# First output chunks of a linear stage computed side by side, input by input, in a two-block transformer kernel on one core

## The chip, the cores and the metric

The kernel runs on one core of a Trainium2 chip. The metric is the device time of one execution in microseconds (us). Before the change the median of three runs is 2328.15 us (2327.82 to 2341.34).

## What is computed

The reference sends 256 tokens of width 1024 (and 256 context tokens) through two blocks. The first block has two layers, each a mixer and a convolutional feed-forward network with modulation and layer norms around them; the second has two attention layers with RMS norms. Cut to the lines that the change touches:

```python
# first block: mLSTM mixer, then feed-forward, then latent attention, then feed-forward
x = _layer_norm(ALPHA * x + gate * (_head_rms_norm(hsum, norm_g) @ w_out), g, b)     # stage mo
h = _modulate(x, shift, scale)
gate, up = jnp.split(h @ w_in, 2, axis=-1)                                           # stage fi
y = (jax.nn.silu(_dwconv(gate, conv_w, conv_b)) * up) @ w_out                        # stage fo
ckv, k_rope = jnp.split(h @ w_dkv, [A_KVLORA], axis=-1)                              # stage dkv
y = attend(q, k, v) @ w_out                                                          # stage ao
# second block
h = _rmsnorm(x, norm_g[layer])
proj = jnp.einsum('bsd,de->bse', h, w_in)                                            # stages eg, eu, ... and okv, okk, ...
x = x + jnp.einsum('bse,ed->bsd', y, w_out[layer])                                   # stage eo
```

All of it is float32 in and out; each product is made of three matmuls of split operands (high times high, high times low, low times high).

## The kernel before

Everything is written out by hand for five engines that meet at semaphores; each engine's instructions run in the order in which its functions issue them. The linear stages run one after another on PE.

**Weights.** A stage's weight matrix is cut into output chunks of 128 columns and each chunk into blocks of up to 8 inputs (a block is 128 x 1024 numbers). Blocks are numbered through the whole kernel in the order in which PE takes them (`Weights.add`, L135). SP loads them into four raw buffers (`sp_weights`, L352). ACT rounds a block into one of four high buffers (`split_hi`, L331, its ACTIVATE on L340), DVE subtracts that from the raw block into one of four low buffers (`split_lo`, L342, its TENSOR_TENSOR on L349) and raises `w_split`. `split_hi` of block n waits until block n-4 is used up (`w_used`, raised by PE after a block's last matmul). ACT and DVE call both helpers in fixed places of their order: while chunk m runs, `act_fm` (L395) splits up to three blocks ahead of the one in use and `dve_fm` (L409) up to two (`AHEAD` is 3: blocks below n+3). So when a stage begins, the low parts of its first two blocks are there, the high part of the third, and DVE comes to the third and fourth in its `dve_fm` of the stage.

**A linear stage.** `pe_fm` (L371) takes chunk after chunk: open a PSUM bank, wait for the block's `w_split`, then for each of its inputs kk three matmuls (L382, L383, L384). During chunk 0 it waits for each input of the stage to be made (`ready(kk)`). `act_fm` and `dve_fm` split ahead and copy finished chunks out (`evac`). Seven PSUM banks go round.

**Around the stages.** The inputs of fi, dkv come out of a layer norm and a modulation: `act_layer_norm`, `dve_layer_norm` (L1218, L1233: centre, squares, root, spread), then `dve_modulate`, `act_modulate`, `pool_modulate` (L599 to L640) make the eight inputs one by one, each with a high and a low part (L638, L605). Those of eg and okv come from `dve_normed` and `act_normed` (L1753, L1766; low part on L1759). Those of mo, ao and eo are the last things made by the mixers before. After each chunk of mo, ao and fo, `pe_residual` (L1190) has PE add the chunk before into a running mean (`pe_mean`, L1181, matmul on L1185), which waits until DVE has copied that chunk out (L1202). After each chunk of eo PE sums squares of the chunk before (`pe_squares`, L866, L872), for which DVE adds the chunk into XB (L2465) and ACT squares it (L879). In fi, ACT takes the first convolution tap of a gate chunk (L1279), then splits on, and DVE takes the other two taps (L689, L692).

| stage | inputs (K) | chunks | width N | first (after the change) |
|---|---|---|---|---|
| mo | 16 | 8 | 512 | 2 |
| fi of layer 0 | 8 | 44 | 512 | 4 |
| dkv, then dq | 8 | 3, then 3 | 512, then 256 | 3 (dq unchanged) |
| ao | 8 | 8 | 256 | 4 |
| fi of layer 1 | 8 | 44 | 256 | 4 |
| eg, then eu | 8 | 4, then 4 | 256 | 4 (eu unchanged) |
| eo | 8 | 8 | 256 | 4 |
| okv, then okk | 8 | 2, then 6 | 256 | 2 (okk unchanged) |

Of the kernel before, what the change touches and what calls it, by code (L numbers as in the profile page):

```python
# [10 lines left out]
ALU = mybir.AluOpType  # L11
# [184 lines left out]
def program(nc, I, out):  # L196
    with ExitStack() as ctx:
# [210 lines left out]

        def dve_fm(e, st, chunks, evac, after=None, beside=0):  # L409

            for m in range(len(chunks)):
                for n in wts.span[st, m]:
                    split_lo(e, n + AHEAD)
                    dve_side.step(sum(inside(k, wts.blocks[n][2], beside) for k in range(8)) if beside else 0)
                if evac:
                    e.wait_ge(s["w_used"], wts.end((st, m)))
                    evac(m, held((st, m)))
                if beside:
                    dve_side.step()
                if after:  # L420
                    after(m)
# [767 lines left out]

        def pe_residual(e, i, st, w, K, hi, lo, t, N, ready=None):  # L1190
            pe_fm(e, st, w, K, cols(0, 8), hi, lo, N, ready=ready,
                  after=lambda m: pe_mean(e, i, st, t, m - 1, N) if m else None)
            pe_mean(e, i, st, t, KD - 1, N)

        def dve_residual(e, i, st, l, part, parts, dst, src):
            def evac(m, ps):
                if m == 0:
                    e.wait_ge(s["x_alpha"], i + 1)
                o = parts[0][1].start
                for n, (j, sl) in enumerate(parts):  # L1200
                    v = slice(sl.start - o, sl.stop - o)
                    t = e.scalar_tensor_tensor(out=dst[:, m, v], in0=ps[:, v], scalar=mod(l, part, m, j), in1=src[:, m, sl],  # L1202
                                               op0=ALU.mult, op1=ALU.add)
                empties(t, (st, m))
            dve_fm(e, st, cols(0, 8), evac)

# [10 lines left out]

        def act_layer_norm(e, i, N, dim, t, sq, mu, rs):  # L1218
# [13 lines left out]

        def dve_layer_norm(e, i, N, dim, t, mu):  # L1233
# [17 lines left out]
        def pe_ffn(e, l, N, hi, lo, uh, ul, t):  # L1251
            pe_fm(e, ("fi", l), I["ffn_w_in"][l], 8, FCOLS, lambda k: hi[:, k, :], lambda k: lo[:, k, :], N,
                  ready=pe_modulated(e, 2 * l + 1))
            pe_residual(e, 2 * l + 1, ("fo", l), I["ffn_w_out"][l], KF, lambda k: uh[:, k, :], lambda k: ul[:, k, :], t, N,
                        ready=lambda k: e.wait_ge(s["ff_lo"], KF * l + k + 1))
# [276 lines left out]
        def pe_first(e):  # L1532
# [7 lines left out]
            for t in range(1, ntile):  # L1540
# [23 lines left out]
        def act_first(e):  # L1564
# [15 lines left out]
            act_fm(e, "mo", cols(0, 8), None)  # L1580
            act_layer_norm(e, 0, TT, D, TX, SQ1, MU[:], RS[:])
# [4 lines left out]
            act_layer_norm(e, 1, TT, D, TX, SQ1, MU[:], RS[:])  # L1586
            act_modulate(e, 2, TT, Hh, tmpM, ("dkv", 0), make=lambda c: act_layer_norm_out(
# [15 lines left out]
        def dve_first(e):  # L1603
# [711 lines left out]
        def pe_second(e):  # L2315
# [126 lines left out]
        def dve_second(e):  # L2442
# [4 lines left out]
            def conv_in(m, ps):  # L2447
# [105 lines left out]
```

## Time and profile before

| what | value |
|---|---|
| median of three runs | 2328.15 us (2327.82 to 2341.34) |
| the profiled execution, whole | 2336.51 us |
| its span, first to last instruction | 2334.8 us |
| mean granted clock of TensorE | 0.916 |
| PE busy | 2115.9 us, 91% of the span |
| DVE, ACT, POOL busy | 1097.5, 916.1, 184.3 us |
| share of the chain that ended last | PE 81%, DVE 10%, ACT 4%, DMA 3%, issue 2% |

Times below count from the span's start. A granted clock of 1.00 is 2.4 GHz and of 0.50 is 1.2 GHz. A "boundary" is the moment at which the first matmul behind a chunk could be issued.

### The profile page before, as it was taken

How to read it: one execution, taken by the hardware profiler on the slowest of the kernel's cores; microseconds unless marked ns; L12 is line 12 of the kernel's file. 1: busy time of each engine (PE TensorE's matmuls, PEld its weight loads, DVE VectorE, ACT ScalarE, POOL GpSimd, SP SyncE). 2: the span in 40 equal slices, each digit the busy share in tenths (PEclk: the TensorE clock that was granted, in tenths of full speed). 3: DMA queues.
4: the chain of work that ended last, by engine and by line, in shares of the span. 5: the costliest groups of instructions: out<-in, count | busy, mean ns of one | idle time of the engine just before them, and what ended most of it. 6: DMA issues, size and time to landing. Idle time of an engine off the chain costs nothing.

```text
span 2334.8 us, 29193 instructions
## 1 busy us (share of the span) xinstructions
PE 2115.9 (91%) x11911; PEld 1773.7 (76%) x11911; DVE 1097.5 (47%) x1698; ACT 916.1 (39%) x1501; POOL 184.3 (8%) x259
## 2 busy tenths in 40 slices
PE   5999999999998889989999978898999758899989
PEld 5788999878875657768888856567999757588757
DVE  4435332424345763254443234345664595434553
ACT  4334232433342442253332234345553424533553
POOL 4200000000001000010000000000000294000000
PEclk8999999999999989989999988798999888678867
DMA  8443343335562332223333221303656523133201
GB/s 236 140 121 95 114 127 127 113 105 171 154 189 90 99 101 76 69 73 99 100 91 98 82 68 38 94 28 109 182 173 181 154 78 94 51 77 98 78 17 37
DMA packets 397221, 246.63 MB, mean 106 GB/s; under 512 B 28199, under 2 KB 393237, under 8 KB 397088
## 3 DMA queue, kind: packets, MB, share of 16 engines
q1 hardware_dynamic: 390672, 228.46, 33.6%
q0 software_dynamic: 6096, 16.11, 2.0%
q8 instruction: 95, 1.56, 0.3%
q10 hardware_dynamic: 320, 0.20, 0.0%
q14 instruction: 38, 0.31, 0.0%
HBM read 239.46 MB, written 5.24 MB: 105 GB/s over the span
## 4 chain that ended last, share of the span: by engine, by line
PE 81%; DVE 10%; ACT 4%; DMA 3%; issue 2%; POOL 0%; SPq 0%; DVEq 0%; ACTq 0%; POOLq 0%
PE bank L382 17%; PE bank L383 17%; PE bank L384 17%; PE bank L437 4%; PE bank L438 3%; PE bank L439 3%; PE bank L872 3%; DVE t L1801 2%; DVE t L349 2%; DMA t<-in_ada_w 2%; PE bank L1066 1%; PE bank L1948 1%; PE bank L554 1%; PE bank L555 1%; PE bank L948 1%
## 5 line engine op out<-in xcount | busy, mean ns | idle before, releaser
L382 PE MATMUL bank<-t,t 128*128 128x512 f32 (+1 forms) x2308 | 820.7, 356 | 49.1 <-DVE t L605 24.9
L383 PE MATMUL bank<-t,t 128*128 128x512 f32 (+1 forms) x2308 | 801.1, 347 | 0.0
L384 PE MATMUL bank<-t,t 128*128 128x512 f32 (+1 forms) x2308 | 800.4, 347 | 0.0
L349 DVE TENSOR_TENSOR t<-t,t 128x1024 fp32r<-128x1024 f32 (+3 forms) x454 | 526.5, 1178 | 536.8 <-ACT t L340 536.5
L340 ACT ACTIVATE t<-t 128x1024 fp32r<-128x1024 f32 (+3 forms) x454 | 458.5, 1017 | 580.6 <-PE bank L384 390.3
L382 PEld LDWEIGHTS bank<-t,t 128*128 128x128 f32 x2308 | 453.3, 196 | 121.6 <-issue 56.2
L383 PEld LDWEIGHTS bank<-t,t 128*128 128x128 f32 x2308 | 454.9, 197 | 49.6 <-issue 2.9
L384 PEld LDWEIGHTS bank<-t,t 128*128 128x128 f32 x2308 | 455.0, 197 | 49.0
L437 PE MATMUL bank<-t,t 128*128 128x256 f32 (+1 forms) x672 | 197.2, 294 | 13.1 <-DVE t L349 7.5
L438 PE MATMUL bank<-t,t 128*128 128x256 f32 (+1 forms) x672 | 195.2, 290 | 0.0
L439 PE MATMUL bank<-t,t 128*128 128x256 f32 (+1 forms) x672 | 194.9, 290 | 0.0
L437 PEld LDWEIGHTS bank<-t,t 128*128 128x128 f32 x672 | 134.1, 200 | 16.0 <-issue 7.7
L438 PEld LDWEIGHTS bank<-t,t 128*128 128x128 f32 x672 | 134.3, 200 | 0.0
L439 PEld LDWEIGHTS bank<-t,t 128*128 128x128 f32 x672 | 134.2, 200 | 0.0
L554 PE MATMUL bank<-t,t 128*128 128x256 f32 x384 | 106.0, 309 | 16.4 <-DVE t L349 16.0
L555 PE MATMUL bank<-t,t 128*128 128x256 f32 x384 | 102.6, 300 | 0.0
L872 PE MATMUL bank<-t,t 128*8 128x128 f32 x428 | 67.0, 328 | 33.1 <-ACT t L879 31.0
L554 PEld LDWEIGHTS bank<-t,t 128*128 128x128 f32 x384 | 79.5, 207 | 21.0 <-issue 12.0
L1202 DVE SCALAR_TENSOR_TENSOR t<-bank,t,t 128x256 f32<-128x256 f32 x48 | 21.7, 481 | 153.3 <-PE bank L384 153.3
L872 PEld LDWEIGHTS bank<-t,t 128*8 128x8 f32 x428 | 44.1, 106 | 55.2 <-issue 33.9
L1323 ACT ACTIVATE t<-bank 128x256 f32<-128x256 f32 (+1 forms) x66 | 27.4, 415 | 136.4 <-PE bank L384 136.4
L555 PEld LDWEIGHTS bank<-t,t 128*128 128x128 f32 x384 | 79.8, 208 | 0.5
(309 smaller groups left out, 1977.6 us busy)
## 6 DMA issues: line engine op xcount, KB each, us to landing
t<-in_ada_w SPq DMA_DIRECT2D x96, 512.0 KB, 5.0
t<-in_ffn_w_in SPq DMA_DIRECT2D x88, 512.0 KB, 3.8
t<-in_m_w_v SPq DMA_DIRECT2D x32, 512.0 KB, 3.4
t<-in_m_w_qk SPq DMA_DIRECT2D x32, 512.0 KB, 4.0
t<-in_ffn_w_out SPq DMA_DIRECT2D x32, 512.0 KB, 3.6
t<-in_e_w_in SPq DMA_DIRECT2D x28, 512.0 KB, 3.7
t<-in_o_w_in SPq DMA_DIRECT2D x18, 512.0 KB, 3.8
t<-in_m_w_og SPq DMA_DIRECT2D x16, 512.0 KB, 4.3
```

What stands on the lines that cost most here:

```text
L340: e.activation(whi[n % SPLIT][:, 0:m], raw[n % RAW][:, 0:m], ACT.Copy).then_inc(s["w_hi"], 1)
L349: e.tensor_tensor(wlo[n % SPLIT][:, 0:m], raw[n % RAW][:, 0:m], whi[n % SPLIT][:, 0:m].bitcast(F32), ALU.subtract).then_inc(s["w_split"], 1)
L382: e.matmul(o, wh[:, k, :], hi(kk), start=kk == 0, stop=False, skip_group_check=True)
L383: e.matmul(o, wh[:, k, :], lo(kk), start=False, stop=False, skip_group_check=True)
L384: t = e.matmul(o, wl[:, k, :], hi(kk), start=False, stop=kk == K - 1, skip_group_check=True)
L437: e.matmul(os[j], hi(kk)[:, c], wh[:, k, :], start=kk == 0, stop=False, skip_group_check=True)
L438: e.matmul(os[j], lo(kk)[:, c], wh[:, k, :], start=False, stop=False, skip_group_check=True)
L439: t = e.matmul(os[j], hi(kk)[:, c], wl[:, k, :], start=False, stop=z, skip_group_check=True)
L554: e.matmul(ps[:, 0:256], lhsT, wh[:, k, :], start=k0 + k == 0, stop=False, skip_group_check=True)
L555: t = e.matmul(ps[:, 0:256], lhsT, wl[:, k, :], start=False, stop=k0 + k == 7, skip_group_check=True)
L872: t = e.matmul(ps[0:8, 0:P], ECOL[:, 7 - i:15 - i], q[:, i * P:i * P + P], start=c + i == 0, stop=c == n - 1 and i == nb - 1, skip_group_c ...
L1801: t = e.scalar_tensor_tensor(out=CY[:, c, :], in0=CIN[:, c, k:k + TC], scalar=pc("a_conv_w_2", 4 * k + c), in1=CY[:, c, :], op0=ALU.mult, ...
```

## The change

A new function takes the first `first` chunks of a stage side by side: it opens all their banks, registers their blocks in the old order, and for each input kk issues the three matmuls of every one of these chunks before it goes on to kk+1. It raises `w_used` for a chunk's blocks only at the chunk's last input. `pe_fm` calls it first, then calls `after(m)` for the chunks so done, then goes on with the rest as before. `dve_fm` gets a `first` too: during chunk 0 it splits blocks below n+4 in place of n+3 (passed in `dve_residual`, so in mo, ao and both fo, and in eo). In the three layer norms ahead of fi and dkv, ACT splits up to the next stage's fourth block between the squares and the square root, and DVE does so between the centring and the root.

```diff
+        def pe_fm_first(e, st, w, K, chunks, hi, lo, N, ready):
+            os, blocks = [], []
             for m, segs in enumerate(chunks):
+                os.append(pe_open(e, (st, m))[0:sum(c for _, c in segs), 0:N])
+                blocks.append([wts.add((st, m), w, k0, nk, segs) for k0, nk in kblocks(K, 8)])
+            for kk in range(K):
+                ready(kk)
+                for m, o in enumerate(os):
+                    n = blocks[m][kk // 8]
+                    if kk % 8 == 0:
+                        e.wait_ge(s["w_split"], n + 1)
...
+                    e.matmul(o, wh, hi(kk), start=kk == 0, stop=False, skip_group_check=True)
+                    e.matmul(o, wh, lo(kk), start=False, stop=False, skip_group_check=True)
+                    t = e.matmul(o, wl, hi(kk), start=False, stop=kk == K - 1, skip_group_check=True)
+                    if kk == K - 1:
+                        t.then_inc(s["w_used"], len(blocks[m]))
+            for m in range(len(chunks)):
+                bank.give((st, m))
+
+        def pe_fm(e, st, w, K, chunks, hi, lo, N, ready=None, after=None, beside=0, first=0):
+            if first:
+                pe_fm_first(e, st, w, K, chunks[:first], hi, lo, N, ready)
+            for m, segs in enumerate(chunks):
+                if m < first:
+                    if after:
+                        after(m)
+                    continue
...
-        def dve_fm(e, st, chunks, evac, after=None, beside=0):
+        def dve_fm(e, st, chunks, evac, after=None, beside=0, first=0):
             for m in range(len(chunks)):
                 for n in wts.span[st, m]:
-                    split_lo(e, n + AHEAD)
+                    split_lo(e, n + (AHEAD if m or not first else SPLIT))
...
@@ dve_residual
-            dve_fm(e, st, cols(0, 8), evac)
+            dve_fm(e, st, cols(0, 8), evac, first=4)
@@ act_layer_norm, after the squares
+            if coming:
+                split_hi(e, wts.span[coming][0] + SPLIT)
             act_sqrt(e, r)
@@ dve_layer_norm, after the centring
+            if coming:
+                split_lo(e, wts.span[coming][0] + SPLIT)
             dve_root(e, LN_R[i], dim)
...
```

The calls that pass the new arguments are those of the table above (`first`), and the layer norms 0, 1 and 2, whose `coming` is the first chunk of fi of layer 0, of dkv, and of fi of layer 1. In eg and okv only PE's call gets `first`; the norms ahead of them get nothing.

## Rows read from the trace of the kernel before

**Rows 1.** The page, part 1: engines, busy time and share of the span.

```profile
PE 2115.9 (91%) x11911; PEld 1773.7 (76%) x11911; DVE 1097.5 (47%) x1698; ACT 916.1 (39%) x1501; POOL 184.3 (8%) x259
```

**Rows 2.** Who waited for whom on PE: total us, times, longest us.

```profile
PE bank L382 <- DVE t L605: 24.9, 20, 6.1
```

**Rows 3.** Windows: busy (count) of PE, PEld, DVE, ACT, POOL; granted clock, DMA share, GB/s.

```profile
882.21:887.21 5.00, 5.00 (x13) 3.94 (x13) 4.20 (x7) 3.92 (x6) 0.00 (x0) 0.50 0.00 0
1001.22:1006.72 5.50, 4.92 (x9) 2.47 (x9) 5.34 (x9) 3.80 (x6) 3.65 (x3) 0.50 0.02 3
...
1397.47:1409.47 12.00, 10.83 (x21) 6.02 (x22) 11.26 (x19) 8.07 (x13) 6.76 (x6) 0.50 0.00 0
...
1606.34:1617.74 11.40, 9.36 (x33) 7.60 (x34) 8.90 (x21) 8.68 (x17) 0.00 (x0) 0.50 0.03 9
...
1833.32:1839.62 6.30, 6.30 (x27) 6.22 (x28) 6.15 (x15) 4.42 (x8) 0.00 (x0) 0.51 0.01 3
...
846.80:849.70 2.90, 1.35 (x11) 1.28 (x11) 2.88 (x4) 1.64 (x3) 0.00 (x0) 1.00 0.06 18
849.70:853.10 3.40, 3.40 (x17) 3.16 (x17) 2.04 (x3) 1.19 (x2) 0.00 (x0) 0.50 0.99 273
...
765.40:774.90 9.50, 7.54 (x44) 5.80 (x44) 6.76 (x7) 3.81 (x6) 0.00 (x0) 1.00 0.71 217
```

**Rows 4.** Timeline of PE in mo: at its start, and at the boundary behind chunk 1.

```profile
883.23 0.63 PE L384 MATMUL bank<-t,t 128*128 128x512 f32 x1
883.66 0.63 PE L382 MATMUL bank<-t,t 128*128 128x512 f32 x1
...
906.45 1.02 PE L1185 MATMUL bank<-t,t 128*128 128x512 f32 x2
906.90 0.79 PE L382 MATMUL bank<-t,t 128*128 128x512 f32 x1
```

**Rows 5.** Timeline of DVE and ACT in mo: third block, first copy out, a refill.

```profile
888.67 1.22 DVE L349 TENSOR_TENSOR t<-t,t 128x1024 fp32r<-128x1024 f32 x1
895.77 0.87 DVE L1202 SCALAR_TENSOR_TENSOR t<-bank,t,t 128x256 f32<-128x256 f32 x2 [3.63 <-PE bank L384]
...
906.71 1.06 ACT L340 ACTIVATE t<-t 128x1024 fp32r<-128x1024 f32 x1 [4.38 <-PE bank L384]
```

**Rows 6.** Timeline of ao: third block on DVE, first matmul of chunk 4.

```profile
1565.62 1.22 DVE L349 TENSOR_TENSOR t<-t,t 128x1024 fp32r<-128x1024 f32 x1
...
1576.62 0.47 PE L382 MATMUL bank<-t,t 128*128 128x256 f32 x1
```

**Rows 7.** Timeline of eg: third and fourth block on DVE; sigmoids behind chunks 2, 3.

```profile
1838.06 2.35 DVE L349 TENSOR_TENSOR t<-t,t 128x1024 fp32r<-128x1024 f32 x2
...
1845.23 0.38 ACT L2382 ACTIVATE t<-bank 128x256 f32<-128x256 f32 x1 [1.55 <-PE bank L384]
...
1848.11 0.38 ACT L2382 ACTIVATE t<-bank 128x256 f32<-128x256 f32 x1 [1.55 <-PE bank L384]
```

**Rows 8.** Timeline of eo: third block, fourth block's high part, first matmul of chunk 4.

```profile
2022.07 1.22 DVE L349 TENSOR_TENSOR t<-t,t 128x1024 fp32r<-128x1024 f32 x1
...
2023.11 1.04 ACT L340 ACTIVATE t<-t 128x1024 fp32r<-128x1024 f32 x1
...
2035.75 0.39 PE L382 MATMUL bank<-t,t 128*128 128x256 f32 x1
```

**Rows 9.** Timeline: ACT behind chunks 2 (fi 0), 2 (dkv), 4 (fi 1); DVE's split.

```profile
1024.81 0.78 ACT L1279 ACTIVATE t<-bank,t 128x512 f32<-128x512 f32 x1 [2.38 <-PE bank L384]
...
1027.07 1.22 DVE L349 TENSOR_TENSOR t<-t,t 128x1024 fp32r<-128x1024 f32 x1
...
1421.36 0.60 ACT L1323 ACTIVATE t<-bank 128x512 f32<-128x512 f32 x1 [3.89 <-PE bank L384]
...
1628.37 0.57 ACT L1279 ACTIVATE t<-bank,t 128x256 f32<-128x256 f32 x1 [1.15 <-PE bank L384]
```

**Rows 10.** Timeline of DVE in layer norm 2: the first instruction of the root.

```profile
1598.79 0.28 DVE L892 TENSOR_SCALAR t<-bank 8x128 f32<-8x128 f32 x1 [4.52 <-PE bank L872]
```

More of the change, by code:

```diff
@@ L369, in pe_block @@
             return [x[n % SPLIT][:, 0:nk * width].rearrange("p (k m) -> p k m", k=nk) for x in (whi, wlo)]
-        def pe_fm(e, st, w, K, chunks, hi, lo, N, ready=None, after=None, beside=0):
+        def pe_fm_first(e, st, w, K, chunks, hi, lo, N, ready):
+            os, blocks = [], []
             for m, segs in enumerate(chunks):
+                os.append(pe_open(e, (st, m))[0:sum(c for _, c in segs), 0:N])
[6 more added lines that the diff above has]
+                        e.wait_ge(s["w_split"], n + 1)
+                    nk = wts.blocks[n][2]
+                    wh, wl = [x[n % SPLIT][:, 0:wts.size(n)].rearrange("p (k m) -> p k m", k=nk)[:, kk % 8, :] for x in (whi, wlo)]
+                    e.matmul(o, wh, hi(kk), start=kk == 0, stop=False, skip_group_check=True)
[13 more added lines that the diff above has]
+                    continue
                 width = sum(c for _, c in segs)
@@ L1188, in pe_mean, with pe_residual @@
                 bank.give(("mean", i))
-        def pe_residual(e, i, st, w, K, hi, lo, t, N, ready=None):
-            pe_fm(e, st, w, K, cols(0, 8), hi, lo, N, ready=ready,
+        def pe_residual(e, i, st, w, K, hi, lo, t, N, ready=None, first=0):
+            pe_fm(e, st, w, K, cols(0, 8), hi, lo, N, ready=ready, first=first,
                   after=lambda m: pe_mean(e, i, st, t, m - 1, N) if m else None)
@@ L1216, in pe_layer_norm, with act_layer_norm @@
             pe_spread(e, r, N)
-        def act_layer_norm(e, i, N, dim, t, sq, mu, rs):
+        def act_layer_norm(e, i, N, dim, t, sq, mu, rs, coming=None):
             r = LN_R[i]
@@ L1231, in act_layer_norm_out, with dve_layer_norm @@
             e.activation(dst[:, c, :], t[:, c, :], ACT.Identity, bias=b(c), scale=g(c)).then_inc(s["ln_out"], 1)
-        def dve_layer_norm(e, i, N, dim, t, mu):
+        def dve_layer_norm(e, i, N, dim, t, mu, coming=None):
             wait_emptied(e, ("mean", i))
@@ L1252, in pe_ffn @@
             pe_fm(e, ("fi", l), I["ffn_w_in"][l], 8, FCOLS, lambda k: hi[:, k, :], lambda k: lo[:, k, :], N,
-                  ready=pe_modulated(e, 2 * l + 1))
+                  ready=pe_modulated(e, 2 * l + 1), first=4)
             pe_residual(e, 2 * l + 1, ("fo", l), I["ffn_w_out"][l], KF, lambda k: uh[:, k, :], lambda k: ul[:, k, :], t, N,
@@ L1341, in pe_mla_inputs @@
         def pe_mla_inputs(e):
-            pe_fm(e, "dkv", I["a_w_dkv"][0], 8, CKV, lambda k: Hh[:, k, :], lambda k: Hl[:, k, :], TT, ready=pe_modulated(e, 2))
+            pe_fm(e, "dkv", I["a_w_dkv"][0], 8, CKV, lambda k: Hh[:, k, :], lambda k: Hl[:, k, :], TT, ready=pe_modulated(e, 2), first=3)
             pe_fm(e, "dq", I["a_w_dq"][0], 8, cols(0, 3), lambda k: Hh[:, k, LAT], lambda k: Hl[:, k, LAT], TC)
@@ L1549, in pe_first @@
             pe_residual(e, 0, "mo", I["m_w_out"][0], 16, lambda k: HNh[k // 4][k % 4 // 2][:, k % 2, :], lambda k: HNl[:, k, :],
-                        TX, TT, ready=lambda k: e.wait_ge(s["hn_lo"], k + 1))
+                        TX, TT, ready=lambda k: e.wait_ge(s["hn_lo"], k + 1), first=2)
             pe_layer_norm(e, 0, SQ1, TT)
@@ L1558, in pe_first @@
             pe_residual(e, 2, "ao", I["a_w_out"][0], 8, lambda k: AOh[:, k, :], lambda k: AOl[:, k, :], TL, TC,
-                        ready=lambda k: e.wait_ge(s["at_lo"], k + 1))
+                        ready=lambda k: e.wait_ge(s["at_lo"], k + 1), first=4)
             pe_layer_norm(e, 2, SQL, TC)
@@ L1580, in act_first @@
             act_fm(e, "mo", cols(0, 8), None)
-            act_layer_norm(e, 0, TT, D, TX, SQ1, MU[:], RS[:])
+            act_layer_norm(e, 0, TT, D, TX, SQ1, MU[:], RS[:], (("fi", 0), 0))
             act_modulate(e, 1, TT, Hh, tmpF, (("fi", 0), 0), make=lambda c: act_layer_norm_out(
@@ L1585, in act_first @@
             act_fm(e, ("fo", 0), cols(0, 8), None)
-            act_layer_norm(e, 1, TT, D, TX, SQ1, MU[:], RS[:])
+            act_layer_norm(e, 1, TT, D, TX, SQ1, MU[:], RS[:], ("dkv", 0))
             act_modulate(e, 2, TT, Hh, tmpM, ("dkv", 0), make=lambda c: act_layer_norm_out(
@@ L1625, in dve_first @@
             dve_residual(e, 0, "mo", 0, 2, BOTH, TX, X)
-            dve_layer_norm(e, 0, TT, D, TX, MU[:])
+            dve_layer_norm(e, 0, TT, D, TX, MU[:], (("fi", 0), 0))
             dve_modulate(e, 1, 0, 3, 4, X, TT, BOTH, Hh, Hl, tmpF, 2, normed_chunk(e, 0), (("fi", 0), 0),
@@ L1631, in dve_first @@
             dve_modulation(e, 2)
-            dve_layer_norm(e, 1, TT, D, TX, MU[:])
+            dve_layer_norm(e, 1, TT, D, TX, MU[:], ("dkv", 0))
             dve_modulate(e, 2, 1, 0, 1, X, TT, BOTH, Hh, Hl, tmpM, 3, normed_chunk(e, 1), ("dkv", 0),
@@ L1638, in dve_first @@
             dve_residual(e, 2, "ao", 1, 2, [(0, LAT)], TL, X)
-            dve_layer_norm(e, 2, TC, D, TL, MUL[:])
+            dve_layer_norm(e, 2, TC, D, TL, MUL[:], (("fi", 1), 0))
             dve_modulate(e, 3, 1, 3, 4, XF, TC, HF, HLh, HLl, tmpG, 4, normed_chunk(e, 2), (("fi", 1), 0),
@@ L2319, in pe_second @@
             pe_spread(e, X_RMS[0], TC)
-            pe_fm(e, "eg", w, 8, cols(512, 4), hb_hi, hb_lo, TC, ready=lambda k: e.wait_ge(s["hb_lo"], k + 1))
+            pe_fm(e, "eg", w, 8, cols(512, 4), hb_hi, hb_lo, TC, ready=lambda k: e.wait_ge(s["hb_lo"], k + 1), first=4)
             pe_fm(e, "eu", w, 8, C4, hb_hi, hb_lo, TC)
@@ L2341, in pe_second @@
             pe_fm(e, "eo", I["w_out_2"][0], 8, cols(0, 8), lambda k: YH[:, k, :], lambda k: YL[:, k, :], TC, ready=y_ready,
-                  after=squares)
+                  after=squares, first=4)
             squares(8)
@@ L2345, in pe_second @@
             w = I["o_w_in_2"][0]
-            pe_fm(e, "okv", w, 8, OKV, hb_hi, hb_lo, TC, ready=lambda k: e.wait_ge(s["hb_lo"], 8 + k + 1))
+            pe_fm(e, "okv", w, 8, OKV, hb_hi, hb_lo, TC, ready=lambda k: e.wait_ge(s["hb_lo"], 8 + k + 1), first=2)
             pe_side.queue += [both(pe_compress(e, 0, W1K), pe_compress(e, 1, W1V)),
@@ L2464, in dve_second @@
             dve_fm(e, "eo", cols(0, 8), lambda m, ps: empties(
-                e.tensor_tensor(XB[:, m, :], XB[:, m, :], ps[:, 0:TC], ALU.add), ("eo", m)))
+                e.tensor_tensor(XB[:, m, :], XB[:, m, :], ps[:, 0:TC], ALU.add), ("eo", m)), first=4)
             dve_root(e, X_RMS[1], D)
```

2 lines of the change are left out of this document (1 added, 1 removed).

## The prediction, made before the change was run

> **What bounds the kernel now.** Three views were read in this order: the page, the waits of PE, then windows and the timeline around each stage that the diff touches. The page says that PE is busy 91% of the span [rows 1], so what PE loses or wins in a stage is lost or won in the whole. The waits of PE hold the target of the change: before L382 PE stood 24.9 us in 20 waits for L605, the low part of a modulated input [rows 2]. Three of these, up to 6.1 us each, are for a stage's first input and stay. The windows show a second loss that no wait row has: where inputs drip in, PE works at a granted clock of 0.50, for 5.50 us in fi 0, 12.00 us in dkv and 11.40 us in fi 1 [rows 3]. Denser work there fills the gaps and should wake the clock sooner.
>
> **Paces.** At half clock a 512-wide matmul starts 0.43 us behind the last (883.23, 883.66) [rows 4]. All 96 matmuls of mo's first two chunks ran from 882.21 to 906.45, 5.00 us of it at half clock, some 11.7 matmuls; the other 84.3 took 19.24 us, so I use 0.2265 us [rows 3, 4]. At 256 wide, a chunk of 24 takes 2.88 us at full clock (1845.23 to 1848.11), 0.12 each [rows 7], and 27 ran in 6.30 us at half, 0.23 each [rows 3]. Dense work began at half clock and stayed there 5.00 us in mo and 6.30 us in eg, and thinner work in fi 0 5.50 us [rows 3]. I take 5.0 us, which costs 2.4 us at either width (5.0 - 11.7 x 0.2265, or 5.0 - 21.7 x 0.12); bounds 1.5 and 3.2.
>
> **Gains: fi 0, dkv, fi 1.** From its first input on PE has 12 matmuls per input (9 in dkv), at least as long as DVE needs to make the next one, so it never waits.
> - fi 0: 1001.22 + 96 x 0.2265 + 2.4 = 1025.4 for four chunks. Before, ACT came 0.36 us behind chunk 2's boundary, at 1024.81 [rows 9], so the boundary behind chunk 3 was 1024.45 + 5.43 = 1029.9. Won: 4.5.
> - dkv: 1397.47 + 72 x 0.2265 + 2.4 = 1416.2, against 1421.36 - 0.36 = 1421.0 [rows 3, 9]. Won: 4.8. The fourth block (dq) is split in the norm, so dq follows at once.
> - fi 1: 1606.34 + 96 x 0.12 + 2.4 = 1620.3. Before, ACT at 1628.37 was 0.3 behind chunk 4's boundary, so chunk 3 ended at 1628.07 - 2.88 = 1625.2 [rows 3, 9]. Won: 4.9.
>
> **What is late next: the refill.** All four split buffers belong to the four chunks, and `w_used` rises only at the last input. In fi, ACT then takes the tap and only behind it the fifth block's high part, and DVE both other taps before the low part. That chain took 1024.81 to 1028.29, 3.48 us [rows 9]; with 0.36 us ahead of it, it ends 3.9 us behind chunk 0's end. Chunks 1 to 3 cover 9 x 0.2265 = 2.0 us of it: PE stands 1.9 us. In fi 1 the chain is shorter (3.1 us, an estimate from its half-wide taps), the cover 1.1: 2.0 us. What is left of the gains: 2.6, 4.8 and 2.9, together 10.3 (bounds 8 and 14).
>
> **Losses: mo, ao, eg, eo.** Here nothing was to be won: their inputs were ready, or came as fast as PE took them (eg: 6.30 us busy of 6.30) [rows 3]. But with K innermost over four chunks, PE needs the third and fourth block at input 0. Before each of these stages DVE has split only two, and does its other work first.
> - mo (two chunks of two blocks): chunk 1's first block is the stage's third; DVE splits it at 888.67 to 889.89 [rows 5], behind the last head's norm. PE does three matmuls at 882.21, then stands to 889.9. Then 93 x 0.2265 + 2.4: 913.4. Then the refill: `after(1)` is the mean of chunk 0, which waits for DVE's copy (0.87 us) [rows 5], and DVE's order has the fifth block's low part (1.22) before it, that ACT's high part (1.06, begun 0.26 us behind a boundary) [rows 5]. 0.26 + 1.06 + 1.22 + 0.87 + some 0.1 less 0.7 covered by chunk 1 = 2.8 us. With 0.45 us for the mean [rows 4] chunk 2 starts at 916.65, before 906.90 [rows 4]: lost 9.8 (8.5 to 10.6).
> - ao: third and fourth block on DVE from 1565.62, 1.14 us apart [rows 6]: PE goes on at 1566.9 and 1568.03, then 87 x 0.12 to 1578.5. The copies, means and the fifth block alternate on DVE; chunk 4 starts 2.05 us later, 1580.5 against 1576.62 [rows 6]: 3.9. PE stands there for most of three us while the clock is up; a fall of 3.4 us, as behind 849.70 [rows 3], costs 1.6. Lost 5.5 (3.9 to 7).
> - eg: the norm's last input goes first on DVE; both blocks end at 1838.06 + 2.35 = 1840.41 [rows 7]. PE does six matmuls at 1833.32 [rows 3], stands, does three more, and has 87 left at 1840.46: + 10.4 + 2.4 = 1853.3. Sigmoid, high and low part refill in 3.0 us, 1.1 covered: 1855.2, against 1848.11 - 0.3 = 1847.8 [rows 7]. Lost 7.4 (6 to 8.2).
> - eo: the third block ends at 2023.29, the fourth's high part at 2024.15 [rows 8], its low part at 2025.4. 87 x 0.12 + 1.2 (half of the 2.4, as PE was busy just before) gives 2037.1. Squares of chunks 0 to 2 alternate with ACT and DVE: 3.7 us, chunk 4 at 2040.8 against 2035.75 [rows 8]: lost 5.0 (3.8 to 7).
>
> Together 27.7. okv takes two chunks whose blocks are both there: 0 (-0.5 to 1).
>
> **The clock behind the refills.** Six refills (mo, fi 0, ao, fi 1, eg, eo) leave PE idle 1.4 to 2.8 us. In 846.80 to 849.70 PE was busy 1.35 of 2.90 us at full clock, and was then at 0.50 for 3.40 us; in 765.40 to 774.90 it was idle 1.96 us of 9.50 and stayed at 1.00 [rows 3]. So I take half of six falls at 1.6 us: 4.8 (0 to 9.6). The Trainium skill ("TensorE: Matmul & The Clock Gate", section "Why this matters for your kernels") tells to avoid idle gaps, but only ones longer than these; by that the term would be 0, and ao's 1.6 too. The row at 849.70 speaks against it, so it is a rival and not the sum.
>
> **What costs nothing.** The splits moved into a norm stand where DVE waits for PE's squares: 4.52 us ahead of the root in the shortest one [rows 10], against two of 1.22 us and ACT's one of 1.06 before them. The buffers that they free let SP load two blocks sooner, into a stretch with a DMA share of at most 0.03 [rows 3]. DVE's one block more in fo waits for blocks that PE uses up before DVE has a chunk to copy. PSUM: four of seven banks are held, three serve the refill.
>
> **Sum.** 27.7 + 4.8 - 10.3 = +22.2 us. The profiled execution took 2336.51 us, 8.4 more than the median of the runs; it would become 2358.7. Carried to the median: 2328.15 + 22.2 = 2350.4.
>
> **The rivals.**
> 1. *Short gaps leave the clock alone*: PE comes back from every refill, and from ao's start, at full clock. 22.2 - 4.8 - 1.6 = 15.8, 2344. For it 765.40, against it 849.70 [rows 3]. It is the Trainium skill's rule above.
> 2. *The third and fourth block are there in time* (the other side, not slower). Place: DVE's L349 at the start of mo, ao, eg, eo. It decides if the third block is split before PE has done input 0 of the chunks that it has. Price: the start stalls, 7.0 + 4.6 + 5.5 + 3.1 = 20.2, which leaves +2: 2330. Against it: DVE reaches that block only at 888.67 and 1838.06, behind work that the diff leaves in place [rows 5, 7].
> 3. *It does what it is for, and the refill is hidden too*: 4.5 + 4.8 + 4.9 won, 2314. Against it the 3.48 us chain with 2.0 us of cover [rows 9].
> 4. *The clock falls at each refill and returns late*: 9.6 in place of 4.8 and 1.0 more in each of five slow starts: +32, 2360. For it, dkv's 12 us at half clock [rows 3].
>
> **How the numbers follow.** Forecast 0.65 (its own range 2343 to 2358), rival 1 0.15, rival 2 0.08, rival 3 0.04, rival 4 0.08. Bounds of the terms: losses 22 to 33, falls 0 to 9.6, gains 8 to 14. The range 2334 to 2360 leaves out rivals 2 and 3 and part of 4. About 1%, 23.3 us, is what a measurement can tell from no change: slower begins at 2351.4. The forecast lies just under it, so 0.30 of its 0.65 is slower; with rival 4 0.38. Faster needs 2304.9, beyond even rival 3: 0.02. Same: 0.60.
>
> **What would show it.** In the profile after: PE idle before a side-by-side L-line for 6 us in mo and about 5 us in eg, released by DVE L349; no waits for L605 but the first; half clock in dkv down from 12 us to about 5; PE idle some 2 us behind the first chunks of fi, released by L349, and behind those of mo by DVE's copy (L1202). I am wrong if mo's and eg's starts show no such wait, or if a stage without them is longer.

## The result and the profile after

The changed kernel takes 2354.11 us (median of 5 runs, 2353.03 to 2360.67), the kernel before 2336.71 on the same chip (5 runs, 2327.82 to 2341.34). The ratio is 1.0088, with an interval of 1.0066 to 1.0109: +20.6 us on 2336.71 (15.4 to 25.5). It lies inside 1%, on the slow side. The profiled executions differ by 21.5 us (2358.03 against 2336.51), of which -4.2 lie ahead of mo, where both kernels hold the same instructions.

The page, part 1, of the changed kernel; it answers to [rows 1], with 3.9 us less of PE's work time at 21.5 us more of span:

```profile
PE 2112.0 (90%) x11911; PEld 1774.2 (75%) x11911; DVE 1098.6 (47%) x1698; ACT 915.1 (39%) x1501; POOL 184.8 (8%) x259
```

The waits of PE (total us, times, longest us). L385 is the first matmul of the three that run side by side, L410 that of the chunks in a row (L382 before); L633 was L605, and L1230 was L1202:

```profile
PE bank L410 <- DVE t L349: 21.5, 10, 5.0
PE bank L385 <- DVE t L633: 16.7, 3, 6.2
...
PE bank L385 <- DVE t L349: 15.3, 6, 6.8
...
PE bank L1213 <- DVE t L1230: 3.6, 2, 2.7
```

The change does what it says. Of 20 waits for a modulated input (24.9 us, [rows 2]) the three first inputs are left side by side. (L410 still waits twice for L633, 2.4 us, in a stage at 60 us that the change doesn't touch.) In their place stand 15.3 us of waits for split weights (L385 for L349), up to 6.8 us each, at the starts of mo, ao, eg and eo, where PE did not stand before. Of the 24.9 us only 6.1 could go: the three first inputs take 6.10, 6.10 and 4.19, and that early stage 2.45.

The table goes from a stage's first matmul to the first one of the chunk behind those side by side (us; half clock in brackets); the last column is the prediction's term:

| stage | before | after | difference | predicted |
|---|---|---|---|---|
| mo | 24.69 (5.0) | 33.87 (10.2) | +9.18 | +9.8 |
| fi 0 | 28.83 (5.5) | 25.89 (4.8) | -2.94 | -2.6 |
| dkv | 23.69 (12.0) | 18.72 (4.9) | -4.97 | -4.8 |
| ao | 12.70 (0) | 17.97 (3.4) | +5.27 | +5.5 |
| fi 1 | 18.95 (11.3) | 15.29 (3.8) | -3.66 | -2.9 |
| eg | 14.59 (6.2) | 20.98 (10.6) | +6.39 | +7.4 |
| eo | 15.03 (3.2) | 21.24 (10.0) | +6.21 | +5.0 |
| okv | 8.20 (4.8) | 8.17 (5.3) | 0 | 0 |
| sum | | | +15.5 | +17.4 |

These are the windows behind it, of the kernel before and then of the changed one, with the columns of [rows 3] (span of the window, busy time of the engines, then granted clock, DMA share, GB/s):

```profile
882.21:906.90 24.69, 24.69 (x99) 20.06 (x99) 11.43 (x18) 10.85 (x11) 0.00 (x0) 0.90 0.29 86
1001.22:1030.05 28.83, 25.86 (x97) 18.60 (x97) 20.34 (x28) 18.51 (x21) 6.78 (x6) 0.90 0.26 78
1397.47:1421.16 23.69, 22.52 (x73) 15.67 (x73) 15.69 (x22) 13.56 (x18) 6.76 (x6) 0.75 0.08 23
1563.92:1576.62 12.70, 12.70 (x104) 12.56 (x103) 6.97 (x12) 4.84 (x6) 0.00 (x0) 1.00 0.46 135
1606.34:1625.29 18.95, 16.91 (x97) 15.15 (x98) 14.69 (x28) 13.83 (x22) 0.00 (x0) 0.70 0.38 106
1833.32:1847.91 14.59, 14.59 (x96) 14.51 (x97) 10.62 (x18) 8.72 (x14) 0.00 (x0) 0.79 0.49 134
2020.72:2035.75 15.03, 15.03 (x109) 13.86 (x108) 7.07 (x11) 6.95 (x10) 0.00 (x0) 0.90 0.46 129
```

```profile
877.98:911.85 33.87, 24.44 (x99) 19.34 (x99) 10.72 (x17) 11.35 (x11) 0.00 (x0) 0.85 0.10 32
1003.71:1029.60 25.89, 24.26 (x96) 19.57 (x97) 13.54 (x22) 14.84 (x17) 6.64 (x6) 0.91 0.00 1
1396.16:1414.88 18.72, 18.72 (x72) 15.26 (x73) 10.79 (x18) 10.70 (x15) 6.66 (x6) 0.87 0.00 0
1561.84:1579.81 17.97, 14.88 (x104) 13.90 (x103) 6.12 (x11) 4.75 (x7) 0.00 (x0) 0.91 0.20 59
1608.90:1624.19 15.29, 13.41 (x96) 13.24 (x97) 8.86 (x22) 10.12 (x18) 0.00 (x0) 0.88 0.01 2
1834.20:1855.18 20.98, 14.88 (x96) 14.11 (x97) 8.21 (x17) 7.46 (x14) 0.00 (x0) 0.75 0.18 51
2029.32:2050.56 21.24, 17.38 (x109) 15.70 (x108) 6.62 (x10) 6.46 (x10) 0.00 (x0) 0.76 0.18 52
```

In dkv PE is busy for all of its 18.72 us. It stood for only 1.17 of 23.69 before, so most of the 4.97 us won there is the clock, which was low for 12.0 us and now for 4.9. In mo PE stands for 9.43 of 33.87. Two places in the timeline show why (start, us, engine, line; in brackets the idle time before and its releaser). mo's start on PE, and the split that it waits for on DVE, answering to [rows 4, 5]:

```profile
878.55 0.39 PE L387 MATMUL bank<-t,t 128*128 128x512 f32 x1
885.71 0.79 PE L385 MATMUL bank<-t,t 128*128 128x512 f32 x1 [6.77 <-DVE t L349]
...
884.43 1.22 DVE L349 TENSOR_TENSOR t<-t,t 128x1024 fp32r<-128x1024 f32 x1
```

PE does chunk 0's three matmuls for input 0 and stands 6.77 us for chunk 1's first block, which DVE subtracts from 884.43 on, behind the last head's norm. The refills behind mo's and fi 0's side-by-side chunks:

```profile
911.32 1.10 PE L1213 MATMUL bank<-t,t 128*128 128x512 f32 x2 [2.67 <-DVE t L1230]
...
1029.60 0.47 PE L410 MATMUL bank<-t,t 128*128 128x512 f32 x1 [1.62 <-DVE t L349]
```

### The profile page after: what moved, and what is told of

It is laid out like the page before. It is cut to its first block and busy times, and to the rows that moved or that the text cites. A ratio compares the mean times of both kernels' runs of the same rounds, so it can differ in the third digit from the quotient of the medians.

```text
span 2356.3 us, 29187 instructions
## 1 busy us (share of the span) xinstructions
PE 2112.0 (90%) x11911; PEld 1774.2 (75%) x11911; DVE 1098.6 (47%) x1698; ACT 915.1 (39%) x1501; POOL 184.8 (8%) x259
## 3 DMA queue, kind: packets, MB, share of 16 engines
q1 hardware_dynamic: 390672, 228.46, 33.3%
## 5 line engine op out<-in xcount | busy, mean ns | idle before, releaser
L349 DVE TENSOR_TENSOR t<-t,t 128x1024 fp32r<-128x1024 f32 (+3 forms) x454 | 527.3, 1179 | 567.9 <-ACT t L340 567.4
L410 PE MATMUL bank<-t,t 128*128 128x512 f32 (+1 forms) x2076 | 732.9, 353 | 26.6 <-DVE t L349 21.5
L411 PE MATMUL bank<-t,t 128*128 128x512 f32 (+1 forms) x2076 | 717.7, 346 | 0.0
L412 PE MATMUL bank<-t,t 128*128 128x512 f32 (+1 forms) x2076 | 717.6, 346 | 0.0
L410 PEld LDWEIGHTS bank<-t,t 128*128 128x128 f32 x2076 | 404.3, 195 | 85.6 <-issue 39.1
L411 PEld LDWEIGHTS bank<-t,t 128*128 128x128 f32 x2076 | 404.8, 195 | 46.1 <-issue 2.9
L412 PEld LDWEIGHTS bank<-t,t 128*128 128x128 f32 x2076 | 404.5, 195 | 44.7
L465 PE MATMUL bank<-t,t 128*128 128x256 f32 (+1 forms) x672 | 196.8, 293 | 14.0 <-DVE t L349 8.4
L466 PE MATMUL bank<-t,t 128*128 128x256 f32 (+1 forms) x672 | 194.6, 290 | 0.0
L467 PE MATMUL bank<-t,t 128*128 128x256 f32 (+1 forms) x672 | 194.4, 289 | 0.0
L465 PEld LDWEIGHTS bank<-t,t 128*128 128x128 f32 x672 | 133.7, 199 | 16.7 <-issue 9.8
L466 PEld LDWEIGHTS bank<-t,t 128*128 128x128 f32 x672 | 133.8, 199 | 0.0
L467 PEld LDWEIGHTS bank<-t,t 128*128 128x128 f32 x672 | 133.7, 199 | 0.0
L582 PE MATMUL bank<-t,t 128*128 128x256 f32 x384 | 103.6, 304 | 16.8 <-DVE t L349 15.7
L385 PE MATMUL bank<-t,t 128*128 128x256 f32 (+1 forms) x232 | 84.9, 366 | 36.4 <-DVE t L633 16.7
L583 PE MATMUL bank<-t,t 128*128 128x256 f32 x384 | 99.8, 294 | 0.0
L582 PEld LDWEIGHTS bank<-t,t 128*128 128x128 f32 x384 | 77.4, 202 | 21.6 <-issue 12.8
L1230 DVE SCALAR_TENSOR_TENSOR t<-bank,t,t 128x256 f32<-128x256 f32 x48 | 21.6, 481 | 139.1 <-PE bank L412 128.3
L385 PEld LDWEIGHTS bank<-t,t 128*128 128x128 f32 x232 | 50.7, 218 | 43.8 <-issue 22.3
```

The lines of the kernel that those rows point to most:

```text
L385: e.matmul(o, wh, hi(kk), start=kk == 0, stop=False, skip_group_check=True)
L465: e.matmul(os[j], hi(kk)[:, c], wh[:, k, :], start=kk == 0, stop=False, skip_group_check=True)
L466: e.matmul(os[j], lo(kk)[:, c], wh[:, k, :], start=False, stop=False, skip_group_check=True)
L467: t = e.matmul(os[j], hi(kk)[:, c], wl[:, k, :], start=False, stop=z, skip_group_check=True)
L582: e.matmul(ps[:, 0:256], lhsT, wh[:, k, :], start=k0 + k == 0, stop=False, skip_group_check=True)
L583: t = e.matmul(ps[:, 0:256], lhsT, wl[:, k, :], start=False, stop=k0 + k == 7, skip_group_check=True)
```

## Experiments

Ratios are against the kernel before on the same chip, and stage times are read as in the table.

**e1 and e2: the stages that won, and those that lost, alone.** e1 takes `first` out of five stages, e2 out of the other three together with their splits in the norms.

One line of each edit, e1's in mo and e2's in fi:

```diff
-                        TX, TT, ready=lambda k: e.wait_ge(s["hn_lo"], k + 1), first=2)
+                        TX, TT, ready=lambda k: e.wait_ge(s["hn_lo"], k + 1))
...
-                  ready=pe_modulated(e, 2 * l + 1), first=4)
+                  ready=pe_modulated(e, 2 * l + 1))
```

> Side by side only in fi 0, dkv and fi 1, with their blocks split in the norm; mo, ao, eg, eo and okv as before the change. Numbers against the kernel before. Theory A (my sum): 2.6, 4.8 and 2.9 us won by stage, 1.6 given back by half of two clock falls behind the refills: -8.7 us. Theory B (short gaps leave the clock alone): -10.3, and no half clock behind the refills of fi 0 and fi 1 (1.6 and 1.9 us long). By the stages of the changed kernel's trace: -2.9, -5.0, -3.7, together -11.6. Theory C (the stages outside the touched ones also changed, +6 us in the profile of the changed kernel): the whole is off from the sum of its stages by some us.

> Side by side only in mo, ao, eg, eo and okv; fi 0, dkv, fi 1 and their norms as before the change. Numbers against the kernel before. Theory A: 9.8 + 5.5 + 7.4 + 5.0 lost, and half of four clock falls, 3.2: +30.9 us. Theory B: 27.7 less ao's fall of 1.6: +26.1. By the stages of the changed kernel's trace: 9.2 + 5.3 + 6.4 + 6.2 = +27.1. With e1 it must make up the whole change: e1 and e2 together near +15 to +17 (-11.6 + 27.1); a sum far from the changed kernel's own difference would mean that the stages act on each other (theory C).

Measured: e1 2332.78 against 2333.59 us, ratio 0.9975 (0.9949 to 1.0001), by stages -2.65, -4.90 and -3.37, together -10.9. e2 2364.78 us, ratio 1.0142 (1.0110 to 1.0174), which is +33.1 us; by stages +9.45, +6.63, +5.90, +6.25 and 0, together +28.2. The stages add up: -10.9 + 28.2 = +17.3, against +15.5 in the changed kernel (ao's half clock lasted 6.8 us here, not 3.4). e1's interval holds both theories, so the whole does not part them, and its -5.8 us by the ratio is 5 short of its stages (-11.9 to +0.2). e2's whole is 4.9 us above its stages; that is taken up with e10 to e12.

**e3: the earlier splits alone.** No stage side by side; the splits in three norms stay.

> No stage side by side; only the splits moved into three norms are left. Theory A: they stand in waits of ACT and DVE and cost or bring nothing by themselves: 0 +/- 1 us against the kernel before; the waits of PE for L633 stay near 25 us. Rival: part of the gain in fi 0, dkv and fi 1 is theirs, as DVE and ACT no longer split between the inputs: one low part of 1.2 us less in each of the three stages, about -3.7 us, and the waits for L633 down to some 21 us.

Measured: ratio 1.0004 (0.9981 to 1.0028). The waits of PE for the modulated inputs in e3:

```profile
PE bank L410 <- DVE t L633: 24.8, 21, 6.1
```

24.8 us, as before (24.9, [rows 2]). The splits by themselves bring nothing that shows (the interval is 4.4 us down to 6.5 us up); the gain is that of running side by side.

**e4 and e9: the start stalls taken away.** e4 splits eg's third and fourth block in the norm. e9 does so for mo and ao too, in waits that DVE and ACT have anyway, and takes three chunks in fi, ao and eg.

```diff
+            split_hi(e, wts.span["eg", 0][0] + SPLIT)
             act_sqrt(e, X_RMS[0])
...
+            split_lo(e, wts.span["eg", 0][0] + SPLIT)
             dve_root(e, X_RMS[0], D)
...
+            split_lo(e, wts.span["mo", 0][0] + SPLIT)
             dve_root(e, 3, 512)
...
+                    if u == 15:
+                        split_lo(e, wts.span["ao", 0][0] + SPLIT)
                     e.wait_ge(s["at_hi"], h + 1)
```

> The changed kernel, and eg's third and fourth block split ahead of the norm's root, as in the fi stages. Against the changed kernel; eg from its first matmul to eu's first took 20.98 us there and 14.59 before the change. Theory A (the start stall is DVE's order: the blocks come behind the norm's eight inputs): PE runs through, the stall of 4.29 us goes and the half clock falls from 10.6 to about 6 us; the refill gap of 1.7 us stays: eg takes 14.6 + 1.7 = 16.3 us, -4.7 us in all, still 1.7 longer than before the change. Rival (running side by side is itself slower for inputs that are ready, by banks or weight loads that change with every matmul group): eg stays above 18 us with no wait for L349 at its start.

> The changed kernel with the start stalls of mo, ao and eg taken away: their third and fourth block are split in a wait that DVE has anyway (ahead of the last head's root, between the last two outputs of the attention, ahead of the norm's root), and fi 0, fi 1, ao and eg take three chunks side by side; eo as in the changed kernel. Stages against the kernel before. Theory A (a start stall is only the place of the split in DVE's order, a refill gap only the lack of a fifth buffer): mo keeps the refill gap of 2.7 us and the mean, +3.2 us; ao 0; eg -1.2; fi 0 -4.5, dkv -4.9, fi 1 -5.4; eo +6.2: together -6.6 us, ratio 0.997. Rival (side by side costs something of its own where inputs are ready): mo and ao stay over +6 and +3 without a wait for L349 at their start.

The window of eg in e4, then those of mo and ao in e9:

```profile
1838.07:1853.16 15.09, 13.40 (x96) 13.22 (x97) 5.92 (x15) 6.52 (x13) 0.00 (x0) 0.88 0.01 2
```

```profile
877.95:905.22 27.27, 24.60 (x100) 19.74 (x99) 8.37 (x15) 10.43 (x10) 0.00 (x0) 0.92 0.01 3
1548.79:1561.69 12.90, 12.90 (x105) 12.64 (x103) 4.63 (x10) 3.66 (x5) 0.00 (x0) 1.00 0.35 101
```

eg takes 15.09 us in e4 (20.98 with the stall), 1.69 of it the refill. In e9 mo costs +2.58 (its refill of 2.67), ao +0.19 with the clock at 1.00 throughout, eg -0.28; with fi 0 -4.76, dkv -5.01, fi 1 -5.52 and eo +6.22 the stages give -6.6, as expected. So a start stall is only the place of the split in DVE's order; side by side costs nothing of its own, and ao's half clock came with its stall. The whole of e9, though, is 2330.29 us, ratio 0.9993 (0.9978 to 1.0009), which is -1.6 us and not -6.6: again 5 us above the stages. e4's ratio is 1.0065 (1.0045 to 1.0085), 5.4 us under the changed kernel's by the two ratios, whose intervals overlap: it is the stage that shows the gain.

**e5 and e8: one buffer left for the refill.** e5 is e1 with three chunks in fi 0 and fi 1; e8 adds eg with three chunks and its early splits.

```diff
-                  ready=pe_modulated(e, 2 * l + 1), first=4)
+                  ready=pe_modulated(e, 2 * l + 1), first=3)
```

> As e1, but three chunks side by side in fi 0 and fi 1 too, not four: the fourth block is there when the three are done, and chunk 3 covers the fifth block's way through ACT and DVE (24 + 6 matmuls: 6.8 us in fi 0, 3.6 in fi 1, against 3.9 and 3.4 of chain). Theory A: the refill gap of 1.6 and 1.9 us is gone and the gains are 4.5 + 4.8 + 4.9: -14.2 us against the kernel before, -3 to -4 against e1. By the changed kernel's stages less their gaps: 4.6 + 5.0 + 5.5 = -15.1. Rival: nine matmuls per input are too few to cover the time DVE needs for the next one, or the late part shows one chunk later: then no better than e1, -9 to -12, with waits of PE for L633 or L349 in fi.

> As e5 (three chunks side by side in fi 0, dkv and fi 1, the other stages as before the change), and eg too: three chunks, with its third and fourth block split ahead of the norm's root. In e4 eg took 15.10 us, of which 1.69 are the refill gap. Theory A (with a buffer in reserve the gap goes): eg 13.4 us against 14.59 before the change, and in all -14.9 - 1.2 = -16.1 us against the kernel before by the stages, ratio 0.993. Rival: the gap moves one chunk on, as the sigmoid, the high part and the low part of the fifth block still follow chunk 0's end, and chunk 3 (2.9 us) and 0.7 us of the others do not cover 3.0 us at the pace seen: eg stays near 15 and the whole near e5.

The windows of fi 0, dkv and fi 1 in e5, in order, and that of eg in e8:

```profile
997.54:1021.84 24.30, 24.30 (x97) 19.86 (x97) 16.45 (x25) 17.46 (x20) 6.65 (x6) 0.89 0.08 23
1386.78:1405.55 18.77, 18.77 (x73) 15.32 (x74) 10.78 (x18) 10.71 (x15) 6.65 (x6) 0.87 0.00 0
1592.22:1605.74 13.52, 13.52 (x97) 13.52 (x97) 9.14 (x22) 10.29 (x18) 0.00 (x0) 0.84 0.01 2
```

```profile
1813.97:1828.27 14.30, 14.30 (x97) 14.30 (x97) 6.59 (x15) 7.19 (x13) 0.00 (x0) 0.78 0.01 2
```

In e5 PE is busy for the whole of all three windows: the refill gaps are gone. Won by stage: 4.53, 4.92 and 5.43, together 14.9. The whole is 2319.21 us (12 runs) against 2333.59, ratio 0.9942 (0.9922 to 0.9962), -13.5 us: this version beats both kernels, the one before by 0.6%. e8 has 2318.84 us, ratio 0.9940 (0.9916 to 0.9964). eg's gap is gone there too, but the clock stayed low for 6.2 us of it (0.78 over 14.30 us) and not for 3.8 as in e4 (0.88 over 15.09), which leaves -0.29 in place of the -1.2 expected. In both runs it was low in one stretch of 6.8 us. That stretch began 3.1 us ahead of eg's first matmul in e4 (1835.0) and 0.7 us ahead in e8 (1813.3), so the clock was not low for longer in e8, only later. Before the change it was low for 6.2 us of eg too, so the -0.29 stands at an equal clock.

**e7: longer refills.** Is the clock lost in a gap of the refill's length? The subtraction of the first refill block is done again, so many times:

```diff
+LATER = {("mo", 2): 4, (("fi", 0), 4): 1, (("fi", 1), 4): 2, ("eu", 0): 3}
...
+                for _ in range(sum(c for k, c in LATER.items() if n == wts.span[k][0])):
+                    dve_step(e.tensor_tensor(wlo[n % SPLIT][:, 0:m], raw[n % RAW][:, 0:m], whi[n % SPLIT][:, 0:m].bitcast(F32),
+                                             ALU.subtract))
+                    e.wait_ge(s["dve_step"], n_dve)
```

> The changed kernel, with the subtraction that makes the first refill block's low part done again: 4 more times for mo, once for fi 0, twice for fi 1, 3 times for eg (1.25 us each with its wait). The gaps of PE behind the chunks side by side become 7.7, 2.9, 4.4 and 5.4 us in place of 2.7, 1.6, 1.9 and 1.7. Theory A (a gap of some us drops the clock): half clock for 3 us or more behind each of the four, 1.6 us lost by each: +12.5 for the gaps and +6.4 for the clock, +18.9 us against the changed kernel. Theory B (such gaps leave the clock alone): full clock behind all four, +12.5. In between: the longer of them drop it and the 2.9 does not, which gives the length from which a single gap in dense work counted here.

The first matmul behind the gaps of fi 0 and fi 1 in e7, and the windows that begin with the next chunk's first matmul in mo, fi 0, fi 1 and eg:

```profile
1046.77 0.47 PE L415 MATMUL bank<-t,t 128*128 128x512 f32 x1 [2.88 <-DVE t L354]
...
1645.94 0.56 PE L415 MATMUL bank<-t,t 128*128 128x256 f32 x1 [4.39 <-DVE t L354]
```

```profile
926.25:929.05 2.80, 2.80 (x7) 1.90 (x6) 2.80 (x4) 0.00 (x0) 0.00 (x0) 0.50 0.89 258
1046.77:1050.17 3.40, 3.40 (x15) 2.81 (x16) 3.37 (x5) 3.15 (x5) 0.00 (x0) 1.00 0.60 169
1645.94:1649.24 3.30, 3.30 (x15) 3.30 (x16) 3.27 (x6) 1.93 (x4) 0.00 (x0) 0.50 0.67 193
1882.38:1888.18 5.80, 5.80 (x27) 5.80 (x28) 2.42 (x3) 0.24 (x1) 0.00 (x0) 0.50 0.79 222
```

Behind 2.88 us of idle PE the clock is 1.00; behind 4.39, 5.47 (eg) and 7.70 us (mo) it is 0.50, for 3.3, 5.8 and 2.8 us. In the changed kernel the refill gaps are 2.67 us at most and no half clock follows any of the six. The Trainium skill ("TensorE: Matmul & The Clock Gate", section "Why this matters for your kernels") warns only of longer gaps than these refills. e7 agrees with it; the 1.55 us ahead of 849.70 [rows 3] and ao's start stall of 1.99 us, both followed by 3.4 us at half clock, show that shorter gaps are not always harmless. The whole of e7 has the ratio 1.0205 (1.0178 to 1.0233), 27 us above the changed kernel by the two ratios. By stages it is 15.0 (1.4 of it in ao, from the clock), and the 11.9 us at half clock behind three gaps lose about half of themselves, 6: theory A's size, behind the three longer gaps only. Together that is 21; the intervals of the two ratios are wide enough (some 8 us) for the other 6. Each gap was seen once; whether gaps of these lengths always do the same is not shown.

**e10 to e12: five us behind the last change.** Compared here is a stretch that holds no edit. In the changed kernel the stretch from okv's third chunk to the end took 273.81 us; in e2, e4, e7 and e9 272.26 to 272.33. In the kernel before, e1, e3, e5 and e8, which leave eo and okv in a row, it took 267.21 to 268.06. Its PE instructions are the same. e10 is e5 with okv side by side, e11 e5 with eo, e12 e5 with both.

> e5 and okv side by side (two chunks), nothing else. In all five kernels so far with eo and okv side by side, the stretch from okv's third chunk to the end took 272.3 to 273.8 us, and in the five without 267.2 to 268.1, of which 136.5 to 139.9 and 126.3 to 129.7 us at half clock; its instructions are the same. Theory D (okv's denser end moves the half clock of the thin work behind it): that stretch takes 272.3 here, +5 us against e5, okv itself 8.2 us as ever. Theory E (it is eo's doing, the longer stage before it, or chance): 267.2 here, 0 against e5.

> e5 and eo side by side (four chunks), nothing else. Theory D: eo +6.2 us and the stretch behind okv at 267.2: +6.2 against e5. Theory E: eo +6.2 and the stretch at 272.3: +11.2 against e5.

> e5 with eo and okv both side by side. Alone, okv left 268.1 us and eo 268.3 us from okv's third chunk to the end (e10, e11), so neither theory D nor E held. Theory F (the two together shift the half clock of the thin work behind okv): 272.3 us, eo +6.2, so +11 us against e5. Theory G (it comes with mo, ao or eg, or with the place of that work in the run): 267 to 268.3 us, +6 against e5.

That stretch in the kernel before, the changed kernel, e5, e10, e11 and e12, in this order:

```profile
2064.86:2332.07 267.21, 248.37 (x1432) 201.37 (x1430) 116.22 (x301) 116.50 (x277) 0.00 (x0) 0.76 0.22 60
```

```profile
2079.75:2353.56 273.81, 254.10 (x1432) 207.20 (x1430) 117.61 (x301) 117.60 (x279) 0.00 (x0) 0.74 0.21 59
```

```profile
2047.31:2314.53 267.22, 248.19 (x1431) 201.44 (x1430) 116.17 (x300) 116.56 (x278) 0.00 (x0) 0.76 0.23 60
```

```profile
2041.87:2309.97 268.10, 249.24 (x1432) 201.90 (x1430) 117.41 (x301) 117.61 (x279) 0.00 (x0) 0.76 0.23 60
```

```profile
2065.25:2333.55 268.30, 249.41 (x1432) 202.48 (x1430) 116.18 (x300) 116.49 (x277) 0.00 (x0) 0.76 0.23 60
```

```profile
2058.05:2330.35 272.30, 252.60 (x1432) 205.70 (x1430) 117.57 (x301) 117.58 (x279) 0.00 (x0) 0.75 0.22 59
```

Theories D and E both missed: each stage alone leaves 268.1 and 268.3 us. Both together give 272.30 us at a granted clock of 0.75, so F held: 5.1 us more than e5. PE's idle time in the stretch grew from 19.0 to 19.7 us only, its busy time from 248.19 to 252.60, so most of the cost is the clock: it was low for 136.5 us in e12 and for 126.3 in e5. The ratios do not contradict it, but their intervals are too wide to part e11 from e12: e10 0.9941 (0.9918 to 0.9964), like e5; e11 0.9984 (0.9965 to 1.0002), some 10 us above e5 where eo's stage and this stretch give 6.2 + 1.1; e12 0.9992 (0.9968 to 1.0017), 11.7 above e5, with 6.2 + 5.1 expected. With these 5.1 us the stages come near the ratios: the changed kernel 15.5 + 5.1 = 20.6 (ratio 1.0088: 20.6), e2 28.2 + 5.1 = 33.3 (33.1), e9 -6.6 + 5.1 = -1.5 (-1.6). Why two stages move the clock there and one does not is not settled.

That these sums close to 0.2 us is luck, for the stretches between the stages, where PE does the same matmuls in the same order, moved too. In the profile of the changed kernel the last stretch cost 6.6 us, not 5.1, and those between the stages changed by -2.5 (mo to fi 0), -0.9, +4.2 (dkv to ao), -0.6, +2.0, +1.3 and +0.1, together +3.7. The first and the third, before and after:

```profile
906.90:1001.22 94.32, 83.23 (x376) 64.84 (x375) 30.02 (x46) 21.99 (x29) 2.42 (x2) 0.94 0.24 67
911.85:1003.71 91.86, 80.64 (x376) 63.29 (x375) 33.13 (x49) 22.33 (x30) 2.55 (x3) 0.97 0.32 92
...
1421.16:1563.92 142.76, 119.98 (x569) 80.67 (x567) 55.66 (x132) 61.34 (x147) 0.00 (x0) 0.88 0.19 50
1414.88:1561.84 146.96, 124.33 (x570) 83.51 (x568) 58.13 (x134) 63.21 (x150) 0.00 (x0) 0.86 0.20 51
```

PE's idle time hardly differs (11.09 and 11.22 us; 22.78 and 22.63): it is the clock. The -2.5 behind mo came again in e2, e4 and e9, which also take mo side by side, so it may belong to that edit; the stretch behind dkv lay between -1.9 and +4.7 us in the runs. Even mo, which e5 leaves alone, took 22.34 us there at a granted clock of 1.00, against 24.69 at 0.90 before. A difference of two or three us in a single profile, where the clock is part of it, is no finding by itself. The table's gains and losses do repeat where a kernel takes a stage side by side in the same way: fi 0 won 2.7 to 2.9 and fi 1 3.4 to 3.7 in three kernels, dkv 4.8 to 5.0 in ten; mo lost 9.2 to 9.5 in three, eg 5.9 and 6.4 in two, eo 6.2 to 6.3 in seven.

## Why the prediction was right, and where it was not

It said +22.2 us; the ratio says +20.6 (15.4 to 25.5). The sum holds, but one of its terms was wrong and others were missing, and they cancel: that the figure came so close is luck. The interval holds rival 1's 15.8 too; the traces, not the whole, tell the two apart.

- **Gains.** Predicted -2.6, -4.8, -2.9; measured -2.94, -4.97, -3.66. (The pace of 0.2265 us does not come out of its working, 19.24 / 84.3 = 0.228; over 96 matmuls that is 0.2 us.) "It never waits" was right: between the first input and the refill PE stands nowhere in the three stages. The refill stalls were sized at 1.9 and 2.0 us and measured 1.62 and 1.88. e3 shows that side by side, not the earlier split, makes the gain; e5 shows that the refill took 4.0 us of it (14.9 against 10.9 in e1).
- **Losses.** Predicted 27.7, measured 27.1. The start stalls are where they were put, behind DVE's L349 in mo (6.77 us, predicted 7.0) and eg (4.29, priced at 5.5 in rival 2). e4 and e9 take them away and the stages come back to between -0.3 and +2.6 us of before, the 2.6 being mo's refill. In eo the step "1.2 (half of the 2.4, as PE was busy just before)" was too small: the clock stayed low until 2039.35, 10.0 us into the stage and 5.3 behind the fourth block's arrival (2034.06). The 87 matmuls left then took 12.84 us, which is 10.44 and the whole 2.4, so the chunks ended 1.2 us later than worked out; the refill took the 3.7 us predicted (2046.90 to 2050.56).
- **Falls.** The term of 4.8 us, "half of six falls at 1.6 us", should have been 0: this is the step that failed. The row at 849.70 [rows 3], where 1.55 us of idle came ahead of a half clock, was taken for a refill's likeness. There PE worked in pieces (1.35 us of 2.90), and a refill is one gap in dense work; in e7 such a gap was followed by half clock at 4.39 us and not at 2.88. That this is what parts them was not tested. Rival 1 had this right. Its sum of 15.8 meets the stages' 15.5, though it also let ao's 1.6 go, and ao did run 3.4 us at half clock behind its start stall of 1.99 us, and at full clock without that stall (e9).
- **What the sum left out.** The prediction looked for the clock only in the changed stages and behind the refills. The 5.1 us behind okv and the moves of the stretches between the stages (+3.7 in this profile) lie outside both; no row of the kernel before shows them.
- **Rivals 2 and 3.** e9 puts rival 2's condition in place for mo, ao and eg, and their stalls go (in mo 6.6 us, priced at 7.0); in the changed kernel it did not hold. Rival 3's hidden refill is e5, with 14.9 us by stages against its 14.2; it needed a buffer in reserve.
- **The absolute time.** 2350.4 was counted from a median of 2328.15; beside the changed kernel the one before measured 2336.71. The difference, not the time, is what the steps are judged by.

## What to carry to other kernels

Run chunks side by side only where inputs drip in more slowly than one chunk's matmuls use them up (with the start stalls gone, ao and eg were still within 0.3 us of before in e9), and keep one split buffer out of it: with three of four chunks the refill hid under the fourth, and 10.9 us of gain became 14.9. With K innermost every block of the group is due at the first input, so first read in the order of the engine that splits what stands ahead of the last of them. Judge such an edit stage by stage, and then compare the stretches that it doesn't touch: here 5.1 of 20.6 us lay in one, and others moved by up to 4.2 us with the clock. Repeat what rests on a single profile.

## What the runs showed of the hardware that was not expected

- One gap of 2.88 us in dense PE work left the granted clock at 1.00; one of 4.39 us was followed by 3.3 us at 0.50. Yet ao's 1.99 us, with six matmuls of the stage ahead of it, was followed by 3.4 us at half clock (6.8 in e2). What parts the two is open.
- The same 1430 or so matmuls behind okv took 267.2 to 268.3 us in seven kernels and 272.3 to 273.8 in six, by the clock that they were granted, wherever in the run they began.
